# Matmuls of constants ahead of five waits of TensorE in a two-layer decoder trunk

## The diff under test

A new step `warm` makes a number of matmuls of 128 columns, with the constant block of ones as both operands, into the bank that stands first in `rest`. It waits until that bank is free, and leaves the list of banks and their holders as they are; the next real matmul of that bank begins with start=True and overwrites what is there. The step stands in five kinds of places:

- pass 0, front: 30 before the projection `a` of the second tile
- passes 1 and 3, pooling: 50 between the second tile and the tile with the samples; the second half of the pooling map follows as before
- pass 2: 25 before the first `out`
- pass 0: 70 before the first `up`

```diff
@@ first_front
-    out += [("a", "", 0, 1, t_b)] + one("diag", 3) + [("a", "", 0, 2, t_b)]
+    out += one("warm", 30) + [("a", "", 0, 1, t_b)] + one("diag", 3) + [("a", "", 0, 2, t_b)]
@@ channels
-    out += one("tap", 2, "newest") + one("tap", 2, "older") + [("pool", "", n, i, t) for i in range(2) for t in tiles] + one("tap", 2, "oldest")
+    out += one("tap", 2, "newest") + one("tap", 2, "older") + [("pool", "", n, 0, t) for t in tiles[0:2]]
+    out += (one("warm", 50) if seg == 1 else []) + [("pool", "", n, 0, t) for t in tiles[2:]]
+    out += [("pool", "", n, 1, t) for t in tiles] + one("tap", 2, "oldest")
@@ schedule
-        out += line.steps()
+        for step in line.steps():
+            if step[0] == "out" and step[2:4] == (2, 0) and step[4] is tiles_of(n)[0]:
+                out.append(("warm", "", n, 25, None))
+            if step[0] == "up" and step[2:4] == (0, 0) and step[4] is tiles_of(n)[0]:
+                out.append(("warm", "", n, 70, None))
+            out.append(step)
@@ pe_program
+        def keep_warm(times):
+
+            b = rest[0]
+            if holder[b] is not None:
+                pe.wait_ge(*holder[b])
+            for _ in range(times):
+                nc.tensor.matmul(self.PB[b][:, 0:128], self.ONB[:], self.ONB[:], start=True, stop=True)
+
...
+            elif what == "warm":
+                keep_warm(m)
```

## The program it belongs to

```python
def trunk_layer(h, p_i, st_a, st_p, st_c, pos0, ...):
    n = rms_norm(h, g_mix)
    z = n @ w_in                                   # 1024 -> 2176
    a_v, a_g, u_b, c_b, c_c, c_x = jnp.split(z, ...)
    glu = a_v * jax.nn.sigmoid(a_g)
    ya = causal_depthwise_conv(concat(st_a, glu), conv_a_w) + conv_a_b      # width 31
    out_a = jax.nn.silu(layer_norm(ya, ln_a_g, ln_a_b))
    pooled = multiscale_pool(concat(st_p, u_b), pos0)                       # means over 2, 4, 8, 16
    out_b = jnp.einsum("btgc,gcd->btgd", pooled, pool_w) * pool_scale
    out_c = c_b * causal_depthwise_conv(concat(st_c, c_c * c_x), conv_c_w)  # width 3
    h = h + jnp.concatenate([out_a, out_b, out_c], axis=-1) @ w_out
    m = rms_norm(h, g_mlp)
    h = h + jnp.square(jax.nn.relu(m @ w_up)) @ w_down                      # 1024 -> 4096 -> 1024
    gate = jax.nn.sigmoid(rms_norm(h, g_ple) @ w_ple_gate)
    return h + gate * (p_i @ w_ple_proj), ...
```

## The kernel as it stood

| | before |
|---|---|
| time, median of 3 (lowest to highest) | 1550.92 us (1548.87 to 1552.1) |
| the profiled execution: its own time | 1558.29 us |
| its span on the slowest core (core 6) | 1557.2 us |
| spans of cores 0 to 3, with granted clock | 1541.4 to 1545.8 us, 0.982 to 0.987 |
| spans of cores 4 to 7, with granted clock | 1551.2 to 1557.2 us, 0.974 to 0.975 |
| PE busy (TensorE matmul) | 1477.2 us, 95% of the span |
| DVE, ACT, POOL busy | 50%, 38%, 35% |
| the chain that ended last | PE 84%, DVE 6%, DMA 3%, issue 3%, ACT 2% |

### One profiled run, no edit

The page is one execution under the profiler, slowest core; times in us unless marked ns, Lnnn a source line. Parts: engine busy times, 40 slices in busy tenths (PEclk is TensorE's granted clock), DMA queues, the critical chain, the costliest instruction groups (busy, mean ns, idle before and its releaser), DMA issues.

```text
span 1557.2 us, 25635 instructions; the slowest of 8 cores (1541.4 to 1557.2 us)
## 1 busy us (share of the span) xinstructions
PE 1477.2 (95%) x8597; PEld 832.0 (53%) x8668; DVE 778.9 (50%) x1342; ACT 587.2 (38%) x1134; POOL 538.2 (35%) x719
## 2 busy tenths in 40 slices
PE   4879999999998999999999899999999799999996
PEld 1534444445465666666464344444556466666654
DVE  5883533424756456522486353341285644433276
ACT  4255543002256654211336544400223575431135
POOL 1625341325222444133431524123442063412415
PEclk9989999999998999999999999999999999999998
DMA  8469554454835545354664655444583545645823
GB/s 185 80 123 209 84 79 61 76 82 71 140 54 95 86 70 81 55 82 81 96 107 73 133 75 75 75 69 69 86 125 61 90 63 83 85 81 109 150 57 111
DMA packets 115710, 142.76 MB, mean 92 GB/s; under 512 B 50592, under 2 KB 57792, under 8 KB 115520
## 3 DMA queue, kind: packets, MB, share of 16 engines
q0 software_dynamic: 58256, 106.08, 45.7%
q1 hardware_dynamic: 57328, 35.04, 8.3%
HBM read 232.13 MB, written 16.95 MB: 160 GB/s over the span
## 4 chain that ended last, share of the span: by engine, by line
PE 84%; DVE 6%; issue 3%; DMA 3%; ACT 2%; SPq 0%; POOL 0%; DVEq 0%; ACTq 0%; POOLq 0%
PE pb L646 49%; PE pb L820 28%; PE pb L659 3%; PE pb L725 2%; DMA yd<-R 1%; DMA H<-xt 1%; DMA WS<-w_up 1%; DVE N L1053 1%; DVE RS L1264 1%; DVE H L1053 1%; PE pb L738 0%; DVE R L1053 0%; DVE R L1274 0%; DMA R<-yd 0%; DVE pb L1388 0%
## 5 line engine op out<-in xcount | busy, mean ns | idle before, releaser
L646 PE MATMUL pb<-N,WS 128*128 128x384 bf16 (+2 forms) x3556 | 633.6, 340 | 11.0 <-ACT R L997 4.0
L646 PEld LDWEIGHTS pb<-N,WS 128*128 128x128 bf16 x3584 | 353.9, 99 | 284.8 <-issue 32.5
L820 PE MATMUL pb<-R,WS 128*128 128x512 bf16 (+2 forms) x2444 | 432.7, 339 | 1.1
L820 PEld LDWEIGHTS pb<-R,WS 128*128 128x128 bf16 x2464 | 240.9, 98 | 191.9 <-issue 1.0
L1372 DVE TENSOR_SCALAR pb<-pb 128x512 f32<-128x512 f32 (+2 forms) x320 | 187.7, 595 | 241.9 <-PE pb L646 217.9
L913 ACT ACTIVATE SQ<-H 128x512 bf16<-128x512 f32 (+2 forms) x250 | 134.7, 540 | 356.1 <-DVE H L1382 327.4
L1029 ACT ACTIVATE R<-pb 128x512 bf16<-128x512 f32 (+2 forms) x320 | 162.8, 514 | 243.0 <-DVE pb L1372 242.4
L1381 DVE TENSOR_TENSOR pb<-pb,RS 128x512 f32<-128x512 f32 (+2 forms) x80 | 47.7, 596 | 288.1 <-PE pb L820 282.7
L1487 POOL TENSOR_TENSOR R<-R,SQ 128x384 f32<-128x384 f32 (+4 forms) x130 | 131.5, 1018 | 173.8 <-ACT SQ L913 167.4
L646 PE MATMUL pb<-R,WS 128*128 128x512 bf16 (+2 forms) x885 | 176.4, 354 | 1.6 <-DVE R L1053 0.9
L646 PEld LDWEIGHTS pb<-R,WS 128*128 128x128 bf16 x896 | 90.3, 101 | 79.5 <-issue 19.9
(11 more groups left out here) (179 smaller groups left out, 1234.6 us busy)
## 6 DMA issues: line engine op xcount, KB each, us to landing
WS<-w_up POOLq DMA_DIRECT2D x128, 256.0 KB, 3.8
WS<-w_down POOLq DMA_DIRECT2D x124, 256.0 KB, 4.7
WS<-w_in POOLq DMA_DIRECT2D x59, 256.0 KB, 4.9
WS<-w_out POOLq DMA_DIRECT2D x32, 256.0 KB, 4.9
WS<-w_pg POOLq DMA_DIRECT2D x24, 256.0 KB, 9.7
H<-xt SPq DMA_DIRECT2D x16, 256.0 KB, 13.7
yt<-H SPq DMA_DIRECT2D x16, 256.0 KB, 4.7
gd<-R SPq DMA_DIRECT2D x12, 256.0 KB, 9.9
```

Of the source, the lines that this page charges most:

```text
L646: ins = nc.tensor.matmul(pb[:, 0:cols], self.WS[self.wslot[i]][:, k0 + k, :], rhs(k), start=(at == 0), stop=(at == len(order) - 1))
L820: ins = nc.tensor.matmul(pb[:, 0:t.w], self.WS[self.wslot[i]][:, k, :], self.HID[:, kq * 8 + k, t.lo:t.lo + t.w], start=(kq == 0 and k == ...
```

## Expected

Matmul work (PE) was taken as 84% of the slowest core's chain. The terms summed as 1550.9 - 3.6 + 0.8 = 1548.1 us; the stated forecast was 1547.8 us, range 1543.8 to 1552.3.

## Timing with the edit

Change in run time: -0.26%.

| | before | after |
|---|---|---|
| time, median of 19 executions each | 1551.5 us | 1547.91 us |
| ratio, with its 95% interval | | 0.9974 (0.9963 to 0.9984) |
| span of the slowest core in the profile | 1557.2 us (core 6) | 1544.6 us (core 7) |
| spans of cores 0 to 3, granted clock | 1541.4 to 1545.8 us, 0.982 to 0.987 | 1537.3 to 1543.9 us, 0.986 to 0.989 |
| spans of cores 4 to 7, granted clock | 1551.2 to 1557.2 us, 0.974 to 0.975 | 1534.8 to 1544.6 us, 0.986 to 0.991 |

The kernel is faster by 0.26%, which is 1551.5 x 0.0026 = 4.0 us. Executions in which all cores of one die lost far more clock than the others are left out of every ratio and mean here.

The account below looks back on a forecast made before the run.

Parts of the forecast that it names:

- Pooling: Passes 1 and 3, wait before the sample tile: about three quarters of 2.2 and 2.6 us lost clock returns, 3.6 us gained.
- First up of pass 0: Wait for w_up before the first up matmuls: 70 constants start real work about 1.4 us late, counted as 0.8 us lost.
- Front of pass 0: Lowered clock costs 1.8 us over 11 us, but the later 2.46 us wait for w_up swallows an earlier arrival; counted 0.
- Out of pass 2: Faster matmuls before the read back of yd, 6.94 us of the chain, only lengthen that wait; counted 0.

## Afterwards

### Why the prediction was right, and where it missed

The forecast was 1547.8 us from 1550.92, 3.1 us less, a ratio of 0.9980; the measured ratio is 0.9974 (0.9963 to 0.9984), 4.0 us less, the median 1547.91 us. That the two times agree to 0.1 us is luck: the kernel before took 1551.5 us over 19 executions, 0.6 us more than the forecast started from, and the gain was 0.9 us larger.

**The main cause.** In the pooling of passes 1 and 3 TensorE waits 4.68 us for VectorE. The 50 matmuls of constants in each of these waits keep TensorE's granted clock at 1.00 behind them. Before, core 6 had 0.63 and 0.56 over the 6 us behind these waits; with the change core 7 has 1.00, and the next 24 matmuls (16 of 384 columns, 8 of 272) take 3.69 us on every core in place of 4.50 to 6.13 us. From the first pooling matmul to the first of the output projection it is 9.7 and 9.8 us in place of 11.5 and 11.4 us (means of the cores). The whole change, run again, took 4.5 us off the mean of the eight spans; without the pooling constants it took 1.0 us off. With a single constant at each place this stage took 11.3 and 11.7 us again, and the 24 matmuls 4.56 to 5.97 us, so activity in the wait is the cause. The time of the slowest core shows it less sharply: the two kernels that have both the pooling and the up constants took 2.2 us (0.6 to 3.8) less than the one that lacks the pooling constants alone, but with the pooling constants alone it was 0.9998 (0.9980 to 1.0016) of the time before. The Trainium skill, in "TensorE: Matmul & The Clock Gate", Part 1: The HAM clock gate, has the clock of TensorE lowered by default and released by activity. These rows agree: 50 matmuls in the wait kept 1.00, and one did not.

**Pooling: the mechanism right, the size partly by luck.** The step took the clock that core 6 lost in the two windows, 2.2 and 2.6 us, let three quarters of it come back, and had 3.6 us. Measured in the mean of the spans: 3.5 us (2.5 to 4.5) by taking these constants out of the whole change, 3.4 us by the two stages (1.8 + 1.6), and 2.4 us (1.1 to 3.6) by these constants alone. No row stood behind the three quarters. What the runs show is that the clock came back whole, and that the average core had less to regain than core 6, whose stage in pass 3 took 12.4 us against 11.4 us in the mean.

**First up of pass 0: wrong in sign in the mean of the cores.** The prediction said that 70 constants (3.9 us) in a wait of 2.46 us delay the real work, and counted 0.8 us of loss. With these constants alone the mean of the spans fell by 1.0 us (0.2 to 1.9), and no change of the kernel's time can be told (0.9999, 0.9985 to 1.0013). The step took one core of one execution for the usual case. In the profile before, cores 0 to 3 waited 5.84 to 7.63 us for the same weights and paid 8.8 to 10.0 us for 32 matmuls that take 7.07 us at full clock; in the profile of the kernel with the pooling constants alone, which has none here, all eight cores waited 3.4 to 7.1 us. The cores that waited little (0 to 3.3 us) were the four that had stretches at a granted clock of 0.81 in that profile; core 6, for one, had 0.87 over 122 to 131 us and 0.84 over 131 to 140 us. They came 1.4 us later to this wait on average, but the larger part of the difference is that they could begin 3.4 us earlier, and why their weights were there sooner stays open. The constants take 4.07 us, and where the wait is short they must delay the real work, as the prediction said; but elsewhere they can remove 1.3 to 2.9 us of lowered clock, and in the mean that is more. For the slowest core no sign can be told.

**Front of pass 0: 0, as counted, by another way.** The prediction let the wait for w_up swallow the earlier arrival. Most went sooner: with front and out constants alone the convolution started 1.9 us earlier, then TensorE waited 3.15 to 3.17 us on every core for a sum of GpSimd, with a lowered clock behind it (0.84 over 8 us on core 0), and 0.4 us was left at the first matmul of the output projection. In the nine profiles all 46 cores that did the 40 matmuls behind the front's wait at full clock (8.79 us) had this new wait, and none of the 26 that took 10.48 us had it. Pooling and up constants without those of front and out took 5.0 us off the mean of the spans, the whole change 4.5 us: no gain by these two places can be told.

**Out of pass 2: 0, as counted.** The prediction let the wait for the read back of yd, which ends after the constants, take any gain. From the first pooling matmul of pass 2 to its first up matmul it is 39.4 us before and after in the two profiles (means of the cores), and with the front and out constants alone it was 39.2 us, against 38.7 and 39.5 us in two kernels without them. The read back of yd still ends the wait where it comes last (4.86 us on the slowest core of the whole change in its second profile).

**The sum** (a gain of 3.6 - 0.8 = 2.8 us, of which the forecast made 3.1) missed mainly by its up term: with +1.0 in place of -0.8 it would have been 4.6 us, against 4.5 us in the mean of the cores and 4.0 us by the ratio of the times. These are two measures, and the terms were measured in the first alone. Run again beside its parts, the whole change came to 0.9984 (0.9969 to 0.9999) by the second.

### What to carry to other kernels

The price of a wait of a matmul-bound kernel is not over when it ends: read the granted clock and the time of the next group of matmuls behind it, and compare that with the same group elsewhere. Work without a result, in a wait whose length other engines set, gave back 1.7 us at each pooling of this kernel; where the wait varies (a DMA), read it on all cores before choosing a size, and where an engine downstream is the limit, the gain turns into a new wait, with a lowered clock of its own. For changes of a few microseconds on 8 cores, the mean of the spans resolves what the time of the slowest core can't; it is not the time that counts, and here that gained less.

### What the runs showed of the hardware that was not expected

A small difference in a wait decided over the clock behind it. Without constants in the front, TensorE waited 1.98 us and the next 40 matmuls of 512 columns took 10.48 us on 5, 7, 7 and 7 of 8 cores in four profiles, else 8.79; with one matmul of 128 columns of constants ahead of the wait 1.81 us were left, and they took 8.79 us on 8 of 8.

The granted clock has a third level, 0.81: 16 matmuls of 512 columns in 4 us of a fully busy PE, where 20 are done at 1.00. It comes while PE is busy and mostly behind no wait: of 105 stretches in the profiles before and after the change, 98 have no wait of TensorE over 0.3 us in them or in the 8 us ahead. In the profile before, the windows of core 6 show 0.81 at 878 to 887, 926 to 930 and 943 to 947 us. In that profile cores 4 to 7 have 18 or 19 such stretches each, and cores 0 to 3 none; after the change each core has 1 to 7, and in the seven profiles of the experiments no core has one. The Trainium skill, in "TensorE: Matmul & The Clock Gate", Part 1: The HAM clock gate, names such a third state, 13/16 of the full clock, as a peak-current limit that takes a whole die and is held while the load lasts. The level agrees with these rows; how long it is held does not, as the stretches here ended after 1 to 16 us of a busy PE, and the measurement decides.
